# The expert gather as two fp32r products of a split hidden state instead of one f32 product

**Trace summary.** How to read it: one execution, slowest core, us unless ns; L and a number is a source line. 1 busy time by engine, 2 the same in 40 slices (tenths; PEclk the granted TensorE clock), 3 DMA queues, 4 the chain that set the end, 5 groups by cost and what they waited for, 6 DMA issues and landing times.

```text
span 1112.7 us, 15633 instructions
## 1 busy us (share of the span) xinstructions
PE 993.4 (89%) x6820; PEld 602.1 (54%) x6820; DVE 323.9 (29%) x744; ACT 227.6 (20%) x471; POOL 30.1 (3%) x56
## 2 busy tenths in 40 slices
PE   3999899899886899979879999999988889998885
PEld 1888758788532434324338876677874343432431
DVE  2121323225531212112270132322374121221116
ACT  1102315100320212111221141241013221211111
POOL 0200000000000000000010000000000000000000
PEclk9899999999997999998989999999999999999898
DMA  9938844665529999999975426865532699999970
GB/s 380 418 113 361 339 184 153 240 210 198 220 85 413 408 429 428 421 428 414 414 300 215 153 90 248 317 232 187 227 152 114 255 428 427 432 423 427 414 333 38
DMA packets 38526, 324.60 MB, mean 292 GB/s; under 512 B 4920, under 2 KB 5048, under 8 KB 9392
## 3 DMA queue, kind: packets, MB, share of 16 engines
q1 hardware_dynamic: 33696, 308.82, 68.0%
q0 software_dynamic: 4320, 13.28, 3.4%
q10 hardware_dynamic: 432, 1.39, 0.3%
HBM read 321.05 MB, written 2.42 MB: 291 GB/s over the span
## 4 chain that ended last, share of the span: by engine, by line
PE 78%; DMA 7%; DVE 6%; ACT 5%; issue 3%; SPq 0%; DVEq 0%; ACTq 0%
PE ps L758 15%; PE ps L657 9%; PE ps L807 8%; PE ps L683 6%; PE ps L862 5%; PE ps L934 5%; PE ps L947 5%; DMA expert_gate_up<-in_w_gu 5%; PE ps L771 5%; PE ps L715 4%; PE ps L586 3%; PE ps L817 3%; PE ps L607 2%; DMA dense<-in_w_ada 2%; PE ps L899 2%
## 5 line engine op out<-in xcount | busy, mean ns | idle before, releaser
L758 PE MATMUL ps<-expert_gate_up,gathered_prompt 128*32 128x512 f32 x768 | 173.6, 606 | 13.9 <-DMA expert_gate_up<-in_w_gu 11.6
L758 PE MATMUL ps<-expert_gate_up,gathered_sample 128*32 128x512 f32 x768 | 173.6, 606 | 0.0
L807 PE MATMUL ps<-expert_down,hiddenT 128*32 128x512 f32 x1024 | 115.6, 595 | 12.2 <-ACT gathered_sample L1134 4.5
L758 PEld LDWEIGHTS ps<-expert_gate_up,gathered_prompt 128*32 128x32 f32 x768 | 49.7, 112 | 126.2 <-issue 124.7
L657 PE MATMUL ps<-hT,dense 128*128 128x256 f32 x512 | 116.0, 385 | 0.0
L657 PEld LDWEIGHTS ps<-hT,dense 128*128 128x128 f32 x512 | 97.5, 193 | 16.2 <-issue 2.8
L715 PE MATMUL ps<-select,x_hat 128*128 128x256 f32 x256 | 74.6, 437 | 11.5 <-DVE select L1471 5.3
L1543 DVE SCALAR_TENSOR_TENSOR y_lo<-ps,slot_weight,y_hi 128x512 fp32r<-128x512 f32 x64 | 48.1, 751 | 103.3 <-ACT y_hi L1166 103.2
L807 PEld LDWEIGHTS ps<-expert_down,hiddenT 128*32 128x32 f32 x1024 | 32.6, 109 | 81.6 <-issue 57.2
L1526 DVE TENSOR_TENSOR hidden<-hidden,ps 128x256 f32<-128x256 f32 x32 | 13.4, 420 | 200.9 <-ACT hidden L1150 200.9
L683 PE MATMUL ps<-dense,hT 128*128 128x256 f32 (+1 forms) x320 | 69.4, 381 | 1.7 <-ACT hT L1091 1.7
(11 more groups left out here) (212 smaller groups left out, 1032.9 us busy)
## 6 DMA issues: line engine op xcount, KB each, us to landing
expert_gate_up<-in_w_gu SPq DMA_DIRECT2D x64, 2048.0 KB, 17.1
expert_down<-in_w_dn SPq DMA_DIRECT2D x64, 1024.0 KB, 12.1
dense<-in_w_ada SPq DMA_DIRECT2D x48, 1024.0 KB, 8.7
dense<-in_w_in SPq DMA_DIRECT2D x28, 1024.0 KB, 9.6
dense<-in_w_o SPq DMA_DIRECT2D x8, 1024.0 KB, 5.3
dense<-in_w_out SPq DMA_DIRECT2D x8, 1024.0 KB, 4.9
dense<-in_w_c SPq DMA_DIRECT2D x4, 1024.0 KB, 24.2
gate<-ada_rows POOLq DMA_DIRECT2D x4, 1024.0 KB, 7.2
```

Source lines behind the costliest of these rows:

```text
L758: last = mm(ps[r0:r0 + 32, q, :], xg[s][:, k, at_:at_ + CAP], w_gu[(i * EPI + 2 * q + j) % SLOTS][:, k, :], start=(k == 0), stop=(k == KD ...
L807: last = mm(ps[32 * e:32 * e + 32, banks[c], :], h, w_dn[(i * EPI + e) % SLOTS][:, f, c * 512:(c + 1) * 512], start=(f == 0), stop=(f == 1 ...
```

**Starting point.**

- median of 3 runs: 1114.25 us (1110.9 to 1114.49)
- profiled execution, its own time: 1114.49 us
- span of the profiled execution: 1112.7 us
- mean granted TensorE clock: 0.963
- TensorE (PE) busy: 993.4 us, 89%
- VectorE (DVE) busy: 323.9 us, 29%
- ScalarE (ACT) busy: 227.6 us, 20%
- DMA, mean over the span: 292 GB/s
- chain that ended last: PE 78%, DMA 7%, DVE 6%, ACT 5%
- gather matmuls (L715): 4% of that chain
- x_hat activation (L1084), 128x1024: 1.24 us

**Task.**

```python
def layer(x, ...):
    ...                                               # mixers, DeepNorm residual
    y = hierarchical_moe(modulate(x, sh2, sc2), ...)  # layer norm * (1 + sc2) + sh2
    x = layer_norm(DEEPNORM_ALPHA * x + g2 * y, ln2_g, ln2_b)

def hierarchical_moe(h, ...):
    ...                                               # top-1 group of 4, top-2 of its 8 experts
    combine = jnp.sum(jax.nn.one_hot(expert_id, N_EXPERTS) * top_w[..., None], axis=-2)
    hid = jax.nn.silu(jnp.einsum('bsd,edf->bsef', h, w_gate)) * jnp.einsum('bsd,edf->bsef', h, w_up)
    hid = hid * combine[..., None]
    return jnp.einsum('bsef,efd->bsd', hid, w_down)   # 32 experts, 256 hidden columns each
```

**Modification.** The gather's f32 product is replaced by two fp32r products that add up in the same PSUM bank: one with `h_hi`, the fp32r copy of `x_hat` that ScalarE makes, and one with `h_lo`, the rest, which VectorE makes by subtraction. `select` becomes an fp32r tile (its transposes read it as f32). The gathers wait for both parts instead of for `x_hat`.

```diff
--- before.py
+++ after.py
@@ -211,8 +211,10 @@
 
         xh2 = arena("x_hat2", 0, [P, 2, D])
         h2T = arena("h2T", 8, [P, 2, KD, P])
+        h_hi = arena("h_hi", 16, [P, 2, D], F32R)
+        h_lo = arena("h_lo", 24, [P, 2, D], F32R)
         xg = [arena("gathered_prompt", 32, [P, KD, CHUNK]), arena("gathered_sample", 40, [P, KD, CHUNK])]
-        sel = arena("select", 48, [P, 2, 2, CHUNK])
+        sel = arena("select", 48, [P, 2, 2, CHUNK], F32R)
         y_hi = arena("y_hi", 52, [P, 2, D], F32R)
         y_lo = arena("y_lo", 60, [P, 2, D], F32R)
         g2 = arena("gate2", 16, [P, 2, D])
@@ -292,7 +294,7 @@
         k_stored, v_stored, c_stored, kr_stored, x_stored = (
             sem("k_stored"), sem("v_stored"), sem("c_stored"), sem("kr_stored"), sem("x_stored"))
         z_ready, out_filled, out_drained = sem("z_ready"), sem("out_filled"), sem("out_drained")
-        x1_ready, xh2_ready = sem("x1_ready"), sem("x_hat2_ready")
+        x1_ready, xh2_ready, hi_ready, lo_ready = sem("x1_ready"), sem("x_hat2_ready"), sem("hi_ready"), sem("lo_ready")
         member_ready, logits_max, gexp_ready, e2_ready, e2_exp, comb_ready, rounds_ready = (
             sem("member_ready"), sem("logits_max"), sem("gexp_ready"), sem("second_ready"), sem("second_exp"),
             sem("combine_ready"), sem("rounds_ready"))
@@ -712,8 +714,9 @@
             def gather(w, n, k, bank, requests):
 
                 for at_, s in enumerate(requests):
-                    last = mm(ps[:, bank, at_ * CHUNK:(at_ + 1) * CHUNK], xh2[:, s, k * P:(k + 1) * P],
-                              sel[:, n % 2, s, :], start=True, stop=True)
+                    for hp, part in enumerate((h_hi, h_lo)):
+                        last = mm(ps[:, bank, at_ * CHUNK:(at_ + 1) * CHUNK], part[:, s, k * P:(k + 1) * P],
+                                  sel[:, n % 2, s, :], start=(hp == 0), stop=(hp == 1))
                 last.then_inc(w["xg_filled"], 1)
 
             def gather_first(w, s):
@@ -739,7 +742,7 @@
 
                 for s in requests:
                     at_ = i % 2 * P
-                    picked = sel[:, i // 2 % 2, s, at_:at_ + P]
+                    picked = sel[:, i // 2 % 2, s, at_:at_ + P].bitcast(F32)
                     tr(ps[:, bank, s * P:(s + 1) * P], picked, ident)
                     last = mm(ps[:, bank, 256 + s * EPI:256 + (s + 1) * EPI], picked, comb[:, s, i * EPI:(i + 1) * EPI],
                               start=True, stop=True)
@@ -962,7 +965,8 @@
                 count(l, 0)
 
                 pe.wait_ge(*reached(m, "sel_ready", 1))
-                pe.wait_ge(xh2_ready, 2 * l + 1)
+                pe.wait_ge(hi_ready, 2 * l + 1)
+                pe.wait_ge(lo_ready, 2 * l + 1)
                 pe.wait_ge(out_drained, 8 * (l + 1))
                 gather_first(m, 0)
                 gathered(m, 4)
@@ -980,7 +984,8 @@
                 if l == 0:
                     turn(6)
                 pe.wait_ge(*reached(m, "sel_ready", 2))
-                pe.wait_ge(xh2_ready, 2 * l + 2)
+                pe.wait_ge(hi_ready, 2 * l + 2)
+                pe.wait_ge(lo_ready, 2 * l + 2)
                 pe.wait_ge(*reached(m, "lo_done", 2))
                 gather_first(m, 1)
                 if l == 0:
@@ -1243,11 +1248,15 @@
                 sqrt(4, 5)
                 sqrt(6, 7)
                 normalise(xh2, 0, 6, xh2_ready)
+                act.wait_ge(xh2_ready, 2 * l + 1)
+                actf(h_hi[:, 0, :], xh2[:, 0, :], ACT.Copy).then_inc(hi_ready, 1)
                 hidden2(l, 0)
                 sqrt(5, 6)
                 gathered_first(m, 0)
                 sqrt(7, 8)
                 normalise(xh2, 1, 7, xh2_ready)
+                act.wait_ge(xh2_ready, 2 * l + 2)
+                actf(h_hi[:, 1, :], xh2[:, 1, :], ACT.Copy).then_inc(hi_ready, 1)
                 request_weights(l, 0)
                 hidden2(l, 1)
                 silu(m, 0, 0, 4)
@@ -1436,6 +1445,11 @@
                 last = V.bn_stats(stats[:, s, i, :], t_res[:, s, at_])
                 if i == 3:
                     link(last)
+
+            def low_hidden(l, s):
+
+                dve.wait_ge(hi_ready, 2 * l + s + 1)
+                V.tensor_tensor(h_lo[:, s, :], xh2[:, s, :], h_hi[:, s, :].bitcast(F32), ALU.subtract).then_inc(lo_ready, 1)
 
             def choose(l, s):
 
@@ -1703,6 +1717,7 @@
                 output(l, 1, 0)
                 prepare(e, 0, 6)
                 output(l, 1, 1)
+                low_hidden(l, 0)
                 output(l, 1, 2)
                 hidden2(l, 0)
                 output(l, 1, 3)
@@ -1715,6 +1730,7 @@
                 gathered_first(m, 0)
                 prepare(e, 1, 7)
                 weigh(l, 0)
+                low_hidden(l, 1)
                 combine(l, 0)
                 hidden2(l, 1)
                 hidden_product(m, 0, 0, 4)
```

**Effect.** Run time went up by 0.57%.

The changed kernel takes 1118.89 us (median, 1118.72 to 1121.72) against 1114.25 us before: ratio 1.0057, 95% interval 1.0039 to 1.0076. It is slower by 0.57%. 1112 us (1105 to 1118) had been forecast.

What follows compares the result with a forecast made beforehand. The prediction took the weight stream (DMA) to bound the expert stage. Early gathers would gain 4 us and slow restarts give back 2, a net 2 us, so 1112 us, range 1105 to 1118.

Steps and rivals of the forecast that it cites:

- the two early gathers bring the weight stream forward by 2 us a layer: Expert stage, ahead of the weight stream: each early gather 1 us shorter, so loads start about 2 us earlier, 4 in all.
- the clock would matter only after long idles: TensorE restarted at about half pace after idles of 5.92 and 9.65 us, which cost up to 3 us.
- an fp32r record takes half the streaming of an f32 one: Gather matmuls: half the streaming per record, about 0.45 us saved per round of a paired gather.
- the paired gathers' gain goes into longer waits for weights: Three paired gathers per layer, in the DMA-bound stretch: their roughly 6 us become longer waits for weights.
- a slow restart gives back about 1 us a layer: Last iteration of a layer: the 2.04 us wait grows towards 6 us, and TensorE's slow restart costs about 1 us.
- the copy and the subtraction fall into slack: Ahead of the gathers: both, 1.24 to 1.3 us each, fit slack of ScalarE and VectorE; routing sets the gather's start.
- a slower kernel would be near 1118 us: Full slow restart in both layers, and subtraction delaying the second request's routing by 1 to 2 us; chance of slower 0.15.

Runs made afterwards that it cites:

- filler products: Changed kernel with each product pair of an early gather issued once more, behind the real pair, into a PSUM bank nobody reads: 1111.44 us, ratio 0.9960 against the kernel before.

**Why the prediction was wrong: the clock in the early gathers.**

**The cause of the measured loss.** Splitting the early gathers keeps TensorE at half clock for longer. With the split in the early gathers alone the kernel took 1121.06 us (ratio 1.0050), with it in the paired gathers alone 1112.60 us (0.9973), against 1118.89 us (1.0057) with both. From the start of a layer's first gather to its first paired gate and up product the changed kernel needs 63.00 and 52.90 us (layers 0 and 1) instead of 59.74 and 48.95, which is 3.26 + 3.95 = 7.2 us; the rest of a layer is at 216 us in both traces. That is more than the 4.6 us by which the medians differ, and what the timed runs had back elsewhere is open. Around the first early gather of layer 0 the granted clock of the changed kernel is at 0.50 for about 10 us, from 287 to 297 us (about 3 us before), and the first 32 gate and up products take 6.14 us instead of 3.64. When the early products were issued twice, so that TensorE streamed about as much as before, the same 32 took 3.64 us and the kernel 1113.80 us (ratio 0.9982). What the copy and the subtraction add is no rival: with them alone the kernel took 1115.05 us (0.9993).

The Trainium skill, page "TensorE: Matmul & The Clock Gate", section "A second HAM failure mode: psum-queue depth-cycling", describes a kernel that cycles through PSUM banks and in which "the PE micro-idles between MM groups frequently enough that HAM oscillates" (HAM is its name for the block that sets TensorE's clock). The trace agrees: two PSUM banks alternate here, the idles between the groups of two to four records are only 0.19 to 0.65 us, and the granted clock falls from 1.00 to 0.50 and comes back.

**That the two early gathers bring the weight stream forward by 2 us a layer: this step failed.** The forecast took each early gather as 1 us shorter, at full clock. The first request's gather is 6.53 us long instead of 6.83 (layer 0) and 7.11 (layer 1), since its later records run at half clock and wait for evictions in between, and then 2.5 us are lost in the gate and up products behind. Behind the second request's gather another 0.85 us are lost in layer 0 and 2.2 us in layer 1. The weight loads that wait for the first iteration were issued 3.3 and 4.0 us later, and the first paired product came as much later. The size was too high as well: where the clock stayed up through a whole early gather, it was 0.36 us shorter (5.55 us with filler products, 5.91 before). With filler products the stretch up to the second request's down products was 0.83 and 0.44 us shorter than before, where 2 us had been forecast for two early gathers.

**That the clock would matter only after long idles: this is the omission behind it.** The forecast counted the clock after idles of 5.9 and 9.7 us and charged it to the last iteration. The profile before had the sign of the other case: its own early gather ran at a granted clock of 0.50 from 290 to 292 us, with idles of at most 1.7 us ahead of it. This gather was then made thinner.

**That an fp32r record takes half the streaming of an f32 one: right.** At full clock the new records start 0.12 us apart, against about 0.22 us before, and a round of a paired gather takes 1.85 us instead of 2.24, so 0.39 us were saved where 0.45 had been estimated. A paired gather with its last eviction (layer 0, first one) takes 7.89 us instead of 9.83.

**That the paired gathers' gain goes into longer waits for weights: right in the sum, not shown in the place.** The DMA share is 1.01 in both kernels and the rest of the layer is 216 us in both, so the 1.9 us that a paired gather saved went into waiting elsewhere. The forecast put this ahead of the last iteration, and there the wait did grow from 2.04 to 4.95 us in layer 0 and from 2.28 to 5.73 in layer 1. But with the paired gathers split alone it was 2.25 and 2.61 us, and with no gather split and only the copies made it was 3.03 and 5.74, so the growth is not shown to come from the split. With the paired gathers split alone the kernel was 0.27% faster; where those 3 us lie is open, as its trace shows no shorter stretch after the first gather of layer 0.

**That a slow restart gives back about 1 us a layer: not shown.** In layer 0 the 64 products behind that wait took 9.09 us instead of 7.07, in layer 1 8.79 instead of 8.77. But with only the copies made, and no gather split, they took 8.61 and 9.14 us.

**That the copy and the subtraction fall into slack: right.** With them alone, and the f32 gather kept, the kernel took 1115.05 us (ratio 0.9993), and the stretch to the first paired product was 59.69 and 48.76 us.

**That a slower kernel would be near 1118 us: near in number by luck.** The forecast named this time for a full slow restart in both layers and a routing chain delayed by the subtraction. The copies alone delayed nothing, and the restart differs from trace to trace; the loss came from the clock in and behind the early gathers.

**What to carry to other kernels.**

Before thinning TensorE's work in a stretch that alternates with evictions, read the granted clock in short windows there: where it already dips, halving the streaming can cost, as here, more behind the stretch than it saves in it. Little of a saving inside a stretch whose weight stream is at a DMA share of 1.01 shows in the time (0.27% here, with the paired gathers split alone); what counts is what lies ahead of the stream's start. Products into a bank that nobody reads, placed behind the real ones, are a cheap test of whether the clock is the cause: here they moved the ratio from 1.0057 to 0.9960.

**What the runs showed of the hardware that was not expected.**

In the first early gather of the changed kernel the granted clock fell to 0.50 and stayed there for about 10 us, although TensorE idled for at most 0.42 us between the groups of that gather and 0.68 us behind it, after idles of 0.91 and 1.68 us ahead of it. The last 5 us of this were gate and up products without a gap. More records in the same stretch (32 fp32r products instead of 16 in an early gather) brought the clock back within the gather, and a kernel with more work was faster: 1113.80 us (ratio 0.9982) against 1118.89 (1.0057).
